# Expert matmuls of a mixture-of-experts layer in plain fp32 on column tiles instead of a three-product split

### What is the reference?

```python
D_MODEL, D_EXPERT, N_EXPERTS, TOP_K = 1024, 3584, 8, 2

def swiglu(h, w1, w3, w2):
    return (jax.nn.silu(h @ w1) * (h @ w3)) @ w2

def moe_ffn(h, w_router, w1, w3, w2):
    logits = (h @ w_router).astype(jnp.float32)
    top_v, top_i = lax.top_k(logits, TOP_K)
    gates = jax.nn.softmax(top_v, axis=-1)
    combine = jnp.sum(jax.nn.one_hot(top_i, N_EXPERTS, dtype=jnp.float32) * gates[..., None], axis=-2)
    combine = combine.astype(h.dtype)
    out = jnp.zeros_like(h)
    for e in range(N_EXPERTS):
        out = out + combine[..., e:e + 1] * swiglu(h, w1[e], w3[e], w2[e])
    return out
```

### Which lines change?

Before, all tokens of an expert are one stationary tile of 128 columns. Now CAP is 96, three groups of 32 tokens; each group is loaded as the stationary operand of the four column tiles of the array (128 rows by 32 columns), and each tile streams another quarter of the weight columns. The operands are the fp32 slots and activations themselves, so the splitting by ScalarE and VectorE is gone, with its buffers. In the bank a group's result lies as four quarters of the columns in four quarters of the partitions: the activations' product and transposes handle 3 x 128 columns, and the result's rows go out by three indirect stores with quarter rows of 256 elements. The gather for the next expert is turned during the one before. The last expert's result is multiplied by the transposed selection in quarters over all eight banks. The dense layers are unchanged.

```diff
@@ -43,7 +43,10 @@
 DE = 3584
 FW = 512
 NG = DE // FW
-CAP = 128
+CAP = 96
+GT = 32
+NJ = CAP // GT
+WC = FW // 4
 TM = T - N_META
 M_TILES = [(N_META, 128), (N_META + 128, 128), (TP, NS)]
...
@@ -188,8 +181,8 @@
         wend = sb("wend", [P, CB, 1 + NCH + NS])
         top_i = sb("top_i", [P, 3, E], U32)
         n_int = sb("n_int", [P, 1], I32)
-        token_i, row_i = sb("token_i", [P, 1], I32), sb("row_i", [P, 1], I32)
-        ids = sb("ids", [P, 6])
+        token_i, row_i = sb("token_i", [P, 1], I32), sb("row_i", [P, NJ], I32)
+        ids = sb("ids", [P, 10])
 
         pools = [ctx.enter_context(nc.psum_tensor(f"bank{i}", [P, 512], F32)) for i in range(8)]
...
@@ -246,20 +239,19 @@
 
         route = ar(14560, 12, 3, E)
 
-        w_hi = [half(f"w_hi{i}", SLOT * i, SLOT) for i in range(HALVES)]
         w_lo = [nc.alloc_sbuf_tensor_at(f"w_lo{i}", [P, SLOT], F32R, offset=ring_at + 4 * SLOT * i).ap() for i in range(RING)]
-        he_hi, he_lo = half("he_hi", 12288, DC, CAP), half("he_lo", 13312, DC, CAP)
+        he = ar(12288, DC, CAP)
 
         chosen, place = (ar(14336 + 30 * i, 3, E + 2) for i in range(2))
         table = ar(14400, 3, E + 2, 3)
-        w_col, w_slot = ar(14496, 3, 3), ar(14508, 1)
+        w_col, w_slot = ar(14496, 3, 3), ar(14508, NJ)
+        row_f = ar(14512, NJ)
         h_tok, y_got = ar(14848, 3, D), ar(14848, 3, 2, D)
-        sel, sel_t = half("sel", 20992, 3, CAP), half("sel_t", 21376, TM)
-        h_got = ar(21648, D)
-        y_row = ar(22672, D)
-        y_hi, y_lo = half("y_hi", 22672, D), half("y_lo", 23696, D)
-        act_e, sil_e = ar(24720, FW), ar(25232, FW)
-        at_hi, at_lo = half("at_hi", 25744, 2, 4, CAP), half("at_lo", 26768, 2, 4, CAP)
+        sel, sel_t = ar(20992, 3, CAP), ar(21280, NJ, TM)
+        h_got = ar(22080, D)
+        y_row = ar(23104, NJ, D // 4)
+        act_e, sil_e = ar(23872, NJ * P), ar(24256, NJ * P)
+        at = ar(24640, 2, NJ, P)
 
         names = ["x_in0", "x_in1", "ones_in", "first_in", "consts", "small_w", "s0_in", "shift_out", "s5_copied", "s5_out", "rw_out", "y_stored",
                  "norm_sq", "norm_ps", "norm_rt", "h_ready", "x_ready", "disc_exp", "disc_ang",
...
@@ -396,8 +388,10 @@
                 pool.wait_ge(S["y_cleared"], 16 * (i // E + 1))
                 pool.wait_ge(S["y_row_out"], i + 1)
                 pool.wait_ge(S["row_out"], i + 1)
-                pool.indirect_dma_start(a["parts"], bass.IndirectOffsetOnAxis(row_i[:, 0:1].bitcast(U32), 0), y_row, None)\
-                    .then_inc(S["y_row_stored"], 16)
+                quarters = a["parts"].rearrange("r (q d) -> (r q) d", q=4)
+                for j in range(NJ):
+                    pool.indirect_dma_start(quarters, bass.IndirectOffsetOnAxis(row_i[:, j:j + 1].bitcast(U32), 0), y_row[:, j], None)\
+                        .then_inc(S["y_row_stored"], 16)
 
             def one_pass(p):
...
@@ -1180,7 +1174,8 @@
                     pe.wait_ge(S["got"], k * 16 + 16)
                     for j in range(4):
                         n = 4 * half_ + j
-                        last = nc.tensor.transpose(pools[6 + half_][:, j * CAP:(j + 1) * CAP], h_got[:, n * P:(n + 1) * P], ident[:])
+                        last = nc.tensor.transpose(pools[6 + half_][:, j * CAP:(j + 1) * CAP], h_got[0:CAP, n * P:(n + 1) * P],
+                                                   ident[0:CAP, 0:CAP])
                     last.then_inc(S["gt_ps"], 1)
 
             def combine_parts(k, n):
@@ -1194,20 +1189,29 @@
                                                ident[0:nt, 0:nt])
                 last.then_inc(S["em_ps"], 1)
 
-            def combine_last(k, n):
-
-                if n % 4 == 0:
-                    pe.wait_ge(S["y_lo"], k * 2 + (n // 4 + 1))
-                pe.wait_ge(S["em_out"], k * 2 * DC + (DC + n - 1))
-                q = slice(n * P, (n + 1) * P)
-                mm(pools[6 + n % 2][:, 0:TM], y_hi[:, q], sel_t, True, False)
-                mm(pools[6 + n % 2][:, 0:TM], y_lo[:, q], sel_t, False, True).then_inc(S["em_ps"], 1)
+            def quarter(k):
+                return slice(GT * k, GT * k + GT)
+
+            def combine_last(k):
+
+                pe.wait_ge(S["sel_out"], k * NJ + NJ)
+                pe.wait_ge(S["y_last_out"], k + 1)
+                pe.wait_ge(S["em_out"], k * 2 * DC + DC)
+                for half_ in range(2):
+                    for j in range(NJ):
+                        for c in range(4):
+                            last = mm(pools[LAST_BANKS[half_][c]][:, 0:TM], y_row[quarter(c), j, half_ * P:(half_ + 1) * P],
+                                      sel_t[quarter(c), j, :], j == 0, j == NJ - 1)
+                            if j == NJ - 1:
+                                last.then_inc(S["em_ps"], 1)
 
             def turn_sel(k):
 
-                for m, (t0, nt) in enumerate(M_TILES):
-                    last = nc.tensor.transpose(pools[3][:, t0 - N_META:t0 - N_META + nt], sel[0:nt, m, :].bitcast(F32), ident[0:nt, 0:nt])
-                last.then_inc(S["sel_ps"], 1)
+                for j, bank in enumerate((6, 7, 3)):
+                    for m, (t0, nt) in enumerate(M_TILES):
+                        for c in range(4):
+                            last = mm(pools[bank][quarter(c), t0 - N_META:t0 - N_META + nt], sel[0:nt, m, quarter(j)], ident[0:nt, 0:nt])
+                    last.then_inc(S["sel_ps"], 1)
 
             def list_slots(i):
 
@@ -1216,15 +1220,18 @@
                     pe.wait_ge(S["row_out"], i + 1)
                     pe.wait_ge(S["st_out"], i)
                 for m, (t0, nt) in enumerate(M_TILES):
-                    last = mm(pools[3][:, 320:323], sel[0:nt, m, :].bitcast(F32), w_col[0:nt, m, :], m == 0, m == 2)
+                    for j in range(NJ + 1):
+                        for c in range(4 if j < NJ else NJ):
+                            last = mm(pools[3][quarter(c), 320 + 4 * j:323 + 4 * j], sel[0:nt, m, quarter(j if j < NJ else c)], w_col[0:nt, m, :],
+                                      m == 0 and j == 0, m == 2, skip_group_check=True)
                 last.then_inc(S["st_ps"], 1)
 
             def expert(i, last_of=None):
 
                 for n, (kind, g, part) in enumerate(ORDER):
-                    pe.wait_ge(S["lo_ready"], i * S_EXPERT + (n + 1))
+                    pe.wait_ge(slot_in[n % RING], (i * (S_EXPERT // RING) + (S_DENSE // RING + n // RING + 1)) * 16)
                     if n == 0:
-                        pe.wait_ge(S["he_lo"], i * 2 + 2)
+                        pe.wait_ge(S["he_out"], i * 2 + 2)
                     if kind == "w1" and part == 0:
 
                         pe.wait_ge(S["eup_silu"], i * NG + (g + 1))
@@ -1232,29 +1239,34 @@
 
                         pe.wait_ge(S["eup_act"], i * NG + (g + 1))
                     if kind != "w2":
-                        w_h, w_l = (t.rearrange("p (k m) -> p k m", k=4) for t in (w_hi[n % HALVES], w_lo[n % RING]))
+                        w = slot(n).rearrange("p (k m) -> p k m", k=4)
                         for c in range(4):
                             q = 4 * part + c
-                            last = split_products(pools[0 if kind == "w1" else 1][:], (he_hi[:, q, :], he_lo[:, q, :]),
-                                                  (w_h[:, c, :], w_l[:, c, :]), q == 0, q == DC - 1)
+                            for j in range(NJ):
+                                for k in range(4):
+                                    last = mm(pools[0 if kind == "w1" else 1][quarter(k), j * WC:(j + 1) * WC], he[:, q, quarter(j)],
+                                              w[:, c, k * WC:(k + 1) * WC], q == 0 and j == 0, q == DC - 1, skip_group_check=True)
                     else:
                         if part == 0:
-                            pe.wait_ge(S["et_lo"], i * NG + (g + 1))
+                            pe.wait_ge(S["et_out"], i * NG + (g + 1))
                             if g == 0:
                                 pe.wait_ge(S["y_row_out"], i + 1)
-                        w_h, w_l = (t.rearrange("p (j m) -> p j m", j=2) for t in (w_hi[n % HALVES], w_lo[n % RING]))
+                        w = slot(n).rearrange("p (j m) -> p j m", j=2)
                         for j in range(2):
                             b = 2 * part + j
-                            for hf in range(2):
-                                q = slice(hf * 512, hf * 512 + 512)
-                                last = split_products(pools[4 + hf][:], (at_hi[:, g % 2, b, :], at_lo[:, g % 2, b, :]),
-                                                      (w_h[:, j, q], w_l[:, j, q]), g == 0 and b == 0, g == NG - 1 and b == 3)
+                            for t in range(NJ):
+                                for k in range(4):
+                                    last = mm(pools[4 + t // 2][quarter(k), t % 2 * 256:t % 2 * 256 + 256], at[:, g % 2, t, quarter(b)],
```

(181 more changed lines are left out.)

6 lines of the change are left out of this document (1 added, 5 removed).

### Where does the old version spend its time?

One profiled execution on the slowest core, in us unless ns is written; L12 is line 12 of the kernel. 1 busy time (PEld: TensorE's weight loads), 2 busy tenths in 40 slices (PEclk: granted clock), 3 DMA queues, 4 the chain that ended last, 5 costly groups with the idle time before them and its releaser, 6 DMA issues.

```text
span 1983.8 us, 34332 instructions
## 1 busy us (share of the span) xinstructions
PE 1902.5 (96%) x14001; PEld 1586.9 (80%) x14001; DVE 1339.9 (68%) x1479; ACT 976.8 (49%) x957; POOL 43.9 (2%) x42
## 2 busy tenths in 40 slices
PE   8999998899999999989799999999999999999996
PEld 6877886899988778967688787887878788788875
DVE  7485345444434374453588888888888888888885
ACT  2232321344311213210577767777777777767763
POOL 0000000000000000000000000000000000000000
PEclk9989989999999899989699999999999999999998
DMA  8522005344443431034399999999999999999982
GB/s 336 131 88 86 2 3 229 145 171 170 171 148 107 108 110 44 4 138 163 147 366 361 372 372 363 362 369 368 377 360 367 367 358 375 367 370 359 418 331 87
DMA packets 70398, 474.70 MB, mean 239 GB/s; under 512 B 8721, under 2 KB 10929, under 8 KB 15065
## 3 DMA queue, kind: packets, MB, share of 16 engines
q1 hardware_dynamic: 65312, 451.27, 60.7%
q0 software_dynamic: 4672, 20.74, 3.4%
q10 hardware_dynamic: 304, 1.08, 0.1%
HBM read 463.92 MB, written 11.30 MB: 240 GB/s over the span
## 4 chain that ended last, share of the span: by engine, by line
PE 48%; ACT 2%; DVE 1%; issue 1%; DMA 0%; DVEq 0%; ACTq 0%
PE bank L462 46%; PE bank L1257 1%; ACT w_hi L1304 1%; PE bank L1183 0%; DVE he_lo L2326 0%; DMA arena<-tokens_dram,token_i 0%; PE bank L1193 0%; DVE arena L2320 0%; ACT he_hi L1304 0%; DVE arena L1711 0%; ACT L1304 0%; DVE w_lo L2373 0%; DVE x L2339 0%; ACT arena L1304 0%; DVE rstd L1709 0%
## 5 line engine op out<-in xcount | busy, mean ns | idle before, releaser
L2373 DVE TENSOR_TENSOR w_lo<-ring,w_hi 128x2048 fp32r<-128x2048 f32 x336 | 754.9, 2284 | 42.0 <-ACT w_hi L1304 40.6
L1304 ACT ACTIVATE w_hi<-ring 128x2048 fp32r<-128x2048 f32 x336 | 625.3, 1911 | 30.1 <-DMA ring<-wstream_dram 29.0
L462 PE MATMUL bank<-arena,ring 128*128 128x280 f32 (+2 forms) x1856 | 434.3, 395 | 18.7 <-DVE arena L1938 7.8
L462 PEld LDWEIGHTS bank<-arena,ring 128*128 128x128 f32 (+1 forms) x1856 | 340.5, 192 | 99.1 <-issue 22.2
L1304 ACT ACTIVATE arena<-bank 128x280 f32<-128x280 f32 (+9 forms) x292 | 131.3, 467 | 559.6 <-PE bank L462 525.3
L462 PE MATMUL bank<-w_hi,he_hi 128*128 128x512 f32 x896 | 361.0, 403 | 9.0 <-DVE he_lo L2326 8.5
L462 PE MATMUL bank<-w_lo,he_hi 128*128 128x512 f32 x896 | 353.5, 394 | 0.0
L462 PE MATMUL bank<-w_hi,he_lo 128*128 128x512 f32 x896 | 353.3, 394 | 0.0
L462 PEld LDWEIGHTS bank<-w_hi,he_hi 128*128 128x128 f32 x896 | 168.8, 188 | 49.7 <-issue 11.9
L462 PEld LDWEIGHTS bank<-w_hi,he_lo 128*128 128x128 f32 x896 | 168.8, 188 | 41.0
L462 PEld LDWEIGHTS bank<-w_lo,he_hi 128*128 128x128 f32 x896 | 169.2, 189 | 36.1
(11 more groups left out here) (277 smaller groups left out, 1766.5 us busy)
## 6 DMA issues: line engine op xcount, KB each, us to landing
ring<-wstream_dram SPq DMA_DIRECT2D x427, 1024.0 KB, 6.5
parts_dram<-zeros_dram POOLq DMA_DIRECT2D x1, 2112.0 KB, 14.0
s<-s_dram POOLq DMA_DIRECT2D x2, 1024.0 KB, 13.7
o_rw_dram<-s POOLq DMA_DIRECT2D x2, 1024.0 KB, 12.5
arena<-parts_dram POOLq DMA_DIRECT2D x2, 1024.0 KB, 11.5
x<-x_dram SPq DMA_DIRECT2D x2, 560.0 KB, 4.4
y_dram<-arena SPq DMA_DIRECT2D x4, 264.0 KB, 2.2
arena<-s_b_dram POOLq DMA_DIRECT2D x2, 512.0 KB, 6.5
```

The costliest lines, as they stand in the source:

```text
L462: return nc.tensor.matmul(out, lhsT, rhs, start=start, stop=stop, **k)
L1304: return nc.scalar.activation(out, in_, func, **k)
L2373: v.tensor_tensor(w_lo[n % RING], slot(n), w_hi[n % HALVES].bitcast(F32), ALU.subtract)\
```

### How fast was the old version?

| | |
|---|---|
| median of 3 runs | 1978.61 us (1977.94 to 1981.24) |
| span of the profiled execution | 1983.8 us |
| PE / PEld busy | 1902.5 us (96%) / 1586.9 us (80%) |
| DVE / ACT busy | 1339.9 us (68%) / 976.8 us (49%) |
| w_lo<-ring,w_hi on DVE | 336 times, 754.9 us, 2284 ns each |
| w_hi<-ring on ACT | 336 times, 625.3 us, 1911 ns each |
| DMA over the whole span | 474.70 MB, 239 GB/s |
| ring<-wstream_dram | 427 loads of 1 MB |

### What happened to the run time?

New time over old: 1.0825, so slower.

The changed kernel takes 2142.97 us (median of 4 runs, 2139.06 to 2152.77) against 1979.92 us before, a ratio of 1.0825, 95% interval 1.0801 to 1.0848: 163 us slower. The profiled execution has a span of 2138.6 us, 155 us more than the one before.

A forecast was written before the change was run, and what follows sets the result against it. TensorE sets the expert stage's pace, the weight stream close behind. Groups give 45 us, start and gather perhaps 8 us, the slot list takes back 5 us: 1931 us; with 7 us for the stream 1938 us, range 1908 to 1985 us.

The forecast's parts named there:

- the sum of TensorE's time: Expert stage: a group of six 1 MB slots takes 16.3 us, 0.8 us less; fifty-six groups give 45 us.
- The prediction's strongest case for a slower time: Expert stage: small-tile weight loads or tiling changes don't hide, a slot costs 2.95 us, about 2010 us; slower 0.15.
- The small stage that served as evidence: A small stage already in that form: 44 records of 68 columns in 0.86 us, 192 of 32 in 1.83 us.
- The pace of the column tiles: Expert matmuls: tiles run together and weight loads hide, so a slot costs 2.63 us against 2.77 us.
- Its guess for the tiling changes: Each group of six slots: 0.2 us for changing the array's tiling, beside 0.33 us for three transposes.
- the split is off the chain: Expert stage: VectorE and ScalarE are busy but off the chain; saving perhaps 8 us over the eight experts.
- the start and the gathers: Around the expert stage: the shorter start and the earlier gather give perhaps 8 us.
- the list of slots: Making the list takes 45 small matmuls instead of three and takes back some 5 us.
- The stream could follow as far as it was asked: Expert weight stream: 386 GB/s asked, 372 GB/s seen; 7 us taken back; if at its ceiling, time near 1970 us.

### Why was the prediction wrong?

**The main cause.** The prediction gave 1938 us, range 1908 to 1985 us, and the kernel took 2143 us, because TensorE waits for its own instructions. The narrow fp32 matmuls need some 6,700 of them for an expert, four for each matmul (two matmul and two weight load records), where the split needed about 1,100, and they have to be fetched in blocks of 256. In 850 us of the expert stage the instruction queue moved 170 blocks, before it moved 4. TensorE uses up a block of 128-column work in 3.5 us, and waits after more than half of these: 153 us of waits without a releaser along the chain of the expert stage, 13 us before. Of the 93 waits over 0.3 us, 92 end 1.2 to 1.9 us after a packet of instructions has landed. With the same kernel's matmuls 256 columns wide instead of 128 a block lasts 7.0 us, no waits are left inside an expert, and the kernel takes 1989 us; with the w2 part made narrow too it takes 2255 us, with 236 us of waits. The columns computed and the stream of weights are equal in all three.

The rivals fall by the runs. The loads of stationary tiles change along with the matmuls, but with every one of them kept and only a quarter of the stream the kernel took 1999 us, so they aren't the main cause. Late weights aren't either, since the 256-column form drew the stream faster (361 GB/s where the changed kernel drew 312, from 1050 to 1900 us) and waited less. That the block must come through DMA engines which the weights keep busy makes it worse: with a quarter of the stream the waits are 48 us instead of 153 us.

**The step that failed** is the sum of TensorE's time. It took the pace of the small tiles, 2.63 us a slot, over to a long stage and had no term for the supply of instructions: it put at nothing what measured 140 us of added waits and nearly 80 us that came with them. The prediction's strongest case for a slower time did not have it either. It asked whether the weight loads of small tiles or the changes of tiling hide, and gave 2010 us if they don't; it counted the records a slot (96 of each kind) and never asked where these instructions come from. (Its 2.95 us a slot would by its own sum have given 1931 us and 336 times 0.32 us, about 2040 us.) The small stage that served as evidence ran 44 and 192 records in a row; it could show the pace of the tiles, but no work that long that the instructions ran out.

**The pace of the column tiles was right.** The prediction took a slot to cost 2.63 us. With a quarter of the stream, six slots took 15.80 us, which is 2.63 us a slot, and in the changed kernel itself TensorE did 288 records, four slots, in 10.56 us where no wait fell in:

```profile
1000.38 10.56 PE bank L456 x288
```

Its guess for the tiling changes (0.53 us with the three transposes) measured 0.48 us.

**That the split is off the chain was right.** VectorE's 427 us and ScalarE's 366 us of 500 us went almost wholly, and what they gave back is at the two ends. The first expert matmul starts at 962.1 us instead of 971.5 us (5.4 us of that lie before the first gather and are not the split's). From the last expert matmul to the end it is 16.4 us instead of 24.9 us, where the last expert's product now runs on all banks without a split; that this accounts for it was not tested. The prediction had 8 us for the start and the gathers. The 5 us that it added for the list of slots did not show where it was read: 90 records took 1.55 us before the first expert, and the 6 of the split kernel 1.50 us.

**The stream could follow as far as it was asked.** It was asked whether 386 GB/s could be had where 372 GB/s was seen. The form with 256 columns and the expert loop written out drew 376 and 377 GB/s, and TensorE waited 5 us in the whole stage, so 372 GB/s was no ceiling. A group took 16.6 us there, and not the 16.3 us that need 386 GB/s; with the DMA engines busy 0.98 and 0.99, whether 386 GB/s can be had was not shown.

**The sum again, with what was measured.** The expert stage, from its first to its last matmul, took 987.5 us before and 1160.1 us after, 173 us more; the ends gave back 18 us. The waits grew by 140 us. The cheaper columns should save 56 times 0.8 us, 45 us, so nearly 80 us are left (173 and 45 less 140), which came with the waits beside their own length. The pipeline drains and fills (128 records take 3.70 us between two waits and 3.5 us, worked out from 2.63 us for 96, in a run without any; over 93 waits that is an estimated 19 us), and the clock goes to its lower level after a long one: the granted clock was 0.50 for 4.6 us behind a wait of 5.1 us, and 0.97 on average in the changed kernel's expert stage where it had been 1.00. Between the levels 0.50 and 1.00 that is some 70 us at the lower one, which costs at most 35 us (an estimate). The two don't make up the 80 us, and the rest stays open. Without the waits the time would probably have come out in the forecast's range: the form with 256-column matmuls and no jump, though another kernel, took 1949 us.

**The part of the loop.** TensorE's loop over the first seven experts jumps back six times. In the 256-column form each jump costs 6.7 us: 4.9 us of waiting, the rest presumably in clock and pipeline (1989 us with the loop, 1949 us with it written out). In the changed kernel the same edit gave 25 us of the 163 us. The Trainium skill, in "Runtime: NRT & Kernel Launch", section "Instruction fetch mechanics", says that TensorE holds 2048 instructions, refilled in blocks of 256, and that a taken branch out of the window forces a fetch before execution goes on. The traces agree on the block of 256 (runs of 128 matmul and 128 weight load records) and, with matmuls of 128 and 256 columns, on the jump (waits of 4.4 to 5.2 us). The same section says that the cost of crossing a block is mostly hidden; here, at 3.5 us to a block, it was not, and the measurement decides.

**What stays open.** The jump leaves no wait above 0.5 us in the form with 512-column matmuls, although that also fetches its instructions (72 blocks in 850 us). Perhaps the matmuls that are already issued last long enough there; this was only argued. Whether the split kernel fetched nothing because the roughly 1,100 instructions of its loop stayed resident was not tried either.

### What carries over to other kernels?

Before splitting a matmul into narrow column tiles, count the instructions that it takes and divide: here a block of 256 instructions lasted 3.5 us with 128-column fp32 pieces, and that was too short, while 7.0 us with 256-column pieces was enough beside a full weight stream. With every piece narrow 182 blocks came in 850 us, one in 4.7 us, so the limit is somewhere near 5 us (an estimate). Put more columns into each instruction before anything else, since the pace per column was the same at 128 and 256. Look for a loop whose body has grown past what TensorE holds; in the 256-column form each jump back cost 6.7 us, and writing seven rounds out removed it. Read off what is waited for: waits without a releaser after a constant number of records, and an instruction queue that moves 170 packets where it moved 4, are what this stall looked like.

### What did the runs show of the hardware?

- Four column tiles of 32 fp32 columns kept the pace of the small stage with a fresh weight load for each 128 or 256 columns, if the instructions were there: 2.63 us a slot over 288 to 480 records, which is 27.4 ns for a record of 128 columns.
- Giving the work to two column tiles at a time was nearly as good. The 256-column form gave tiles 0 and 1 six matmuls in turn and then tiles 2 and 3 six, and its six slots took 16.13 us against 15.80 us.
- A wait for instructions ended 1.2 to 1.9 us after the packet of 16 KB had landed, in 92 of 93 cases.
- A wait at a jump was 4.4 to 5.2 us long beside a stream of over 300 GB/s and 2.9 to 3.5 us beside about 100 GB/s, although the instruction blocks are only 1% of the DMA time.
- After an idle time of 5.1 us TensorE's clock was granted at 0.50 (1.2 GHz) for all of the 4.6 us behind it that were read.
